# Gate and up matrices loaded in another row order, with norms that write their features to match

**Profiler page.** One profiled execution on the slowest core, in us unless ns is written; L12 is line 12 of the kernel. 1 busy time (PEld: TensorE's weight loads), 2 busy tenths in 40 slices (PEclk: granted clock), 3 DMA queues, 4 the chain that ended last, 5 costly groups with the idle time before them and its releaser, 6 DMA issues.

```text
span 847.8 us, 11278 instructions
## 1 busy us (share of the span) xinstructions
PE 789.7 (93%) x4548; PEld 464.6 (55%) x4548; DVE 271.0 (32%) x789; ACT 180.6 (21%) x453; POOL 54.4 (6%) x47
## 2 busy tenths in 40 slices
PE   6999999999999999999669999989999999999873
PEld 5888568955644344435338768554653444344331
DVE  1455765543511211111124124342631111111214
ACT  2342341522111011101012125551211110111102
POOL 1010220011100000000004000000300000000001
PEclk9999999999999999999899999999999999999978
DMA  9963253275799999999999640216999999999992
GB/s 310 385 222 130 96 173 100 100 297 178 249 383 392 393 397 392 392 396 392 392 391 382 238 151 9 91 50 242 397 397 386 397 393 392 396 393 392 391 397 89
DMA packets 110051, 248.93 MB, mean 294 GB/s; under 512 B 4968, under 2 KB 7600, under 8 KB 110000
## 3 DMA queue, kind: packets, MB, share of 16 engines
q1 hardware_dynamic: 104864, 241.18, 76.3%
q0 software_dynamic: 1456, 5.26, 1.9%
q10 hardware_dynamic: 3680, 1.77, 0.9%
HBM read 247.13 MB, written 1.06 MB: 293 GB/s over the span
## 4 chain that ended last, share of the span: by engine, by line
PE 81%; DVE 7%; DMA 5%; SPq 2%; issue 1%; ACT 1%; POOL 0%; ACTq 0%; POOLq 0%; DVEq 0%
PE bank L929 18%; PE bank L601 17%; PE bank L957 10%; PE bank L908 6%; DMA arena<-in_moe_w_down 5%; PE bank L966 4%; PE bank L1221 3%; PE bank L851 3%; SPq L504 2%; PE bank L980 2%; PE bank L923 2%; PE bank L1207 2%; PE bank L610 2%; PE bank L1173 1%; PE bank L574 1%
## 5 line engine op out<-in xcount | busy, mean ns | idle before, releaser
L1272 ACT ACTIVATE arena<-bank 128x512 f32<-128x512 f32 (+7 forms) x158 | 72.4, 463 | 505.0 <-PE bank L929 145.9
L929 PE MATMUL bank<-arena 128*64 128x512 f32 x704 | 155.3, 594 | 0.0
L601 PE MATMUL bank<-xT,arena 128*128 128x256 f32 x640 | 145.7, 386 | 1.0 <-DVE xT L1640 0.9
L601 PEld LDWEIGHTS bank<-xT,arena 128*128 128x128 f32 x640 | 122.3, 193 | 19.8 <-issue 3.1
L929 PEld LDWEIGHTS bank<-arena 128*64 128x64 f32 x704 | 49.7, 137 | 95.6 <-issue 95.3
L957 PE MATMUL bank<-arena 128*64 128x512 f32 x352 | 80.0, 596 | 0.0
L2043 DVE COPY arena<-bank 64x512 f32<-64x512 f32 x24 | 16.7, 694 | 134.4 <-PE bank L957 134.4
L908 PEld LDWEIGHTS bank<-arena,xN 128*128 128x128 f32 x448 | 53.0, 192 | 6.6 <-issue 4.8
L908 PE MATMUL bank<-arena,xN 128*128 128x128 f32 x448 | 54.4, 275 | 1.4 <-ACT arena L1272 1.4
L2267 POOL TENSOR_TENSOR xN<-xN,arena 128x512 f32<-128x512 f32 x14 | 20.1, 1448 | 542.0 <-DVE xN L1850 542.0
L980 PE MATMUL bank<-arena 128*32 128x256 f32 x512 | 35.8, 441 | 15.5 <-DMA arena<-in_moe_w_up 15.5
(11 more groups left out here) (232 smaller groups left out, 746.7 us busy)
## 6 DMA issues: line engine op xcount, KB each, us to landing
arena<-in_moe_w_gate SPq DMA_DIRECT2D x32, 2048.0 KB, 15.6
arena<-in_moe_w_up SPq DMA_DIRECT2D x32, 2048.0 KB, 17.6
arena<-in_moe_w_down SPq DMA_DIRECT2D x28, 2048.0 KB, 19.0
arena<-in_a_w_in SPq DMA_DIRECT2D x7, 2048.0 KB, 21.2
arena<-in_b_w_kv SPq DMA_DIRECT2D x4, 2048.0 KB, 20.3
arena<-in_a_w_out SPq DMA_DIRECT2D x2, 2048.0 KB, 8.1
arena<-in_moe_w_down SPq DMA_DIRECT2D x4, 1024.0 KB, 19.6
arena<-in_b_w_q SPq DMA_DIRECT2D x2, 2048.0 KB, 21.5
```

The lines of the kernel that those rows point to most:

```text
L601: last = pe.matmul(ps(name, i)[:, 0:T], slot(n)[:, kc, ct * P:(ct + 1) * P], xT[:, kc, :], start=kc == 0, stop=kc == KC - 1)
L929: last = pe.matmul(GU[par][64 * half:64 * half + 64, :], xeT[:, kc, par * CAP:(par + 1) * CAP], w[:, :, kc, 256 * half:256 * half + 256], ...
L1272: return act.activation(out_, in_, f, **kw)
```

**Starting point.**

| what | value |
|---|---|
| median of 3 runs | 852.99 us |
| profiled execution | 849.87 us (span 847.8 us) |
| TensorE products busy | 789.7 us (93%) |
| chain that ended last, TensorE | 81% of the span |
| chain, DMA (down matrices) | 5% |
| q1 (the queue of SyncE) | 104864 packets, 241.18 MB |
| HBM read | 247.13 MB |

**Reference program.**

```python
def grouped_moe(x, router_w, router_b, w_gate, w_up, w_down):
    probs = softmax(x @ router_w + router_b)
    ...                       # two experts of the best group of four, weights gate
    y = 0
    for e in range(16):       # w_gate[e], w_up[e]: 1024 x 512; w_down[e]: 512 x 1024
        h = silu(x @ w_gate[e]) * (x @ w_up[e])
        y = y + gate[..., e:e + 1] * (h @ w_down[e])
    return y

for l in range(2):
    h = mixer(l, x)           # layer 1: x @ b_w_q, x @ b_w_kv
    x = layer_norm(ALPHA * x + h, ln_w[l, 0], ln_b[l, 0])
    y = grouped_moe(x, ...)
    x = layer_norm(ALPHA * x + y, ln_w[l, 1], ln_b[l, 1])
```

**Patch.** Gate and up matrices, the query and key-value matrices and the router are read with feature 8p + j on partition p, chunk j. For the experts one partition then holds eight neighbouring rows of a matrix, one run of 16 KB; the query and key-value loads take 512 of 1024 or 2048 columns and keep runs of 2 KB. The norms 0 to 2 write xN in that order (`mixed`), the scaling, the adding of the bias and the residual products read and write it so, and turning xN into xT now waits for both halves of a norm. The norm's weights by partition (`lnc`) come by two loads in place of two loads, a transposition and a copy. In `four_lite`, `turn_lite(3)` moves ahead of `down_lite(2)`, and products of 256 columns into an unused result (`stay_warm`) are added: 2, 4 and 6 around the last experts and 2 before each last scattering.

```diff
+WARM = (2, 4, 6, 2)
+        def spread(v):
+            return v.rearrange("p (q j) -> p q j", j=KC)
+        def mixed(tt, n):
+            half = D // KC // 2
+            return xN[:, tt, :].rearrange("p (j q) -> p q j", j=KC)[:, half * n:half * n + half, :]
...
+        def w_mixed(w, c):
+            return w[:, c:c + 512].rearrange("(p k) n -> p k n", p=P)
...
-                src = w[layer, bass.ds(which[layer, e] if e >= FIXED else e, 1)].rearrange("o (k p) n -> p (o k) n", p=P)
+                src = w[layer, bass.ds(which[layer, e] if e >= FIXED else e, 1)]
+                src = src.rearrange("o (k p) n -> p (o k) n" if part == "d" else "o (p k) n -> p (o k) n", p=P)
...
-                stream(BASE_B + 3 * half, w_cols(b_w_q[0], 512 * half))
+                stream(BASE_B + 3 * half, w_mixed(b_w_q[0], 512 * half))
...
                 for i in (2 * tt, 2 * tt + 1):
                     wait_emptied(pe, ("ya", "y0", "yb")[r - 1], i)
+                for i in (2 * tt, 2 * tt + 1):
                     transposes(f"xT{r}", i, [xN[:, tt, kc * P:(kc + 1) * P] for kc in range(4 * (i % 2), 4 * (i % 2) + 4)])
...
-            filled(pe.transpose(ps("lnc")[:, 0:64], lnr[0:64, :], ident[0:64, 0:64]), "lnc")
...
                 def scatter_last(half):
+                    stay_warm(WARM[3], 5)
...
                     pe.wait_ge(s["ht_ready"], NE - 2)
+                    stay_warm(WARM[0], 5)
                     gate_up_lite(3)
                     down_lite(1)
                     turn_lite(2)
+                    turn_lite(3)
+                    pe.wait_ge(s["ht_ready"], NE)
+                    stay_warm(WARM[1], 5)
                     down_lite(2)
-                    turn_lite(3)
+                    stay_warm(WARM[2], 5)
...
-            act.dma_start(lnr[0:32, :], ln_w.rearrange("l k (t c) -> (l k t) c", c=P)).then_inc(ld_lnr, 16)
-            act.dma_start(lnr[32:64, :], ln_b.rearrange("l k (t c) -> (l k t) c", c=P)).then_inc(ld_lnr, 16)
+            for i, src in enumerate((ln_w, ln_b)):
+                act.dma_start(lnc[:, i, :, :], src.rearrange("l k (p t) -> p (l k) t", p=P)).then_inc(ld_lnc, 16)
...
-                emptied(go(xN[:, tt, 0:512], ps(y, 2 * tt)[:, :], ACT.Identity,
-                           scale=rstd[:, tt:tt + 1], bias=nmr[:, tt:tt + 1]), y, 2 * tt)
+                dst, src = (mixed(tt, 0), spread(ps(y, 2 * tt)[:, :])) if r < 3 else (xN[:, tt, 0:512], ps(y, 2 * tt)[:, :])
+                emptied(go(dst, src, ACT.Identity, scale=rstd[:, tt:tt + 1], bias=nmr[:, tt:tt + 1]), y, 2 * tt)
```

More of the change, by code:

```diff
@@ L221, in build @@
         cwr = view(13440, P)
-        lnr = view(14592, P)
         ab = tiny(TT, 16)
@@ L274, in build @@
         fill("qk2", 8, low4)
-        fill("lnc", 1, (4,))
         order.extend((("kk", 0, 5), ("kk", 2, 6)))
@@ L365, in build @@
         ld_att, ld_lnp, ld_bias, st_bias, st_out = (sem(n) for n in ("ld_att", "ld_lnp", "ld_bias", "st_bias", "st_out"))
-        ld_lnr, ld_id, ld_gates, ld_start = sem("ld_lnr"), sem("ld_id"), sem("ld_gates"), sem("ld_start")
+        ld_lnc, ld_id, ld_gates, ld_start = sem("ld_lnc"), sem("ld_id"), sem("ld_gates"), sem("ld_start")
         ld_first = sem("ld_first")
@@ L554, in _ @@
             for half in range(2):
-                stream(BASE_B + 3 * half, w_cols(b_w_q[0], 512 * half))
-                stream(BASE_B + 3 * half + 1, w_cols(b_w_kv, 512 * half))
-                stream(BASE_B + 3 * half + 2, w_cols(b_w_kv, 1024 + 512 * half))
+                stream(BASE_B + 3 * half, w_mixed(b_w_q[0], 512 * half))
+                stream(BASE_B + 3 * half + 1, w_mixed(b_w_kv, 512 * half))
+                stream(BASE_B + 3 * half + 2, w_mixed(b_w_kv, 1024 + 512 * half))
             for n in range(2):
@@ L676, in _ @@
                             sum_gates()
-            pe.wait_ge(ld_lnr, 32)
-            before_fill(pe, "lnc")
-            filled(pe.transpose(ps("lnc")[:, 0:64], lnr[0:64, :], ident[0:64, 0:64]), "lnc")
             def raw_products(name, q0, b):
@@ L832, in residual @@
                     before_fill(pe, name, i)
-                    pe.matmul(ps(name, i)[:, :], alphaI, xN[:, tt, n * 512:(n + 1) * 512], start=True, stop=alone)
+                    rows_ = mixed(tt, n) if alone else xN[:, tt, n * 512:(n + 1) * 512]
+                    pe.matmul(ps(name, i)[:, :], alphaI, rows_, start=True, stop=alone)
             def turn_heads_a(tt):
@@ L1249, in _ @@
                 tt, n = i // 2, i % 2
-                pe.matmul(ps("yb", i)[:, :], alphaI, xN[:, tt, n * 512:(n + 1) * 512], start=False, stop=False)
+                pe.matmul(ps("yb", i)[:, :], alphaI, mixed(tt, n), start=False, stop=False)
             for i in (2, 3):
@@ L1282, in _ @@
             act.dma_start(view(5120, BLK * BLK // 2), consts[:, C_START:C_ALL]).then_inc(ld_start, 16)
-            act.dma_start(lnr[0:32, :], ln_w.rearrange("l k (t c) -> (l k t) c", c=P)).then_inc(ld_lnr, 16)
-            act.dma_start(lnr[32:64, :], ln_b.rearrange("l k (t c) -> (l k t) c", c=P)).then_inc(ld_lnr, 16)
+            for i, src in enumerate((ln_w, ln_b)):
+                act.dma_start(lnc[:, i, :, :], src.rearrange("l k (p t) -> p (l k) t", p=P)).then_inc(ld_lnc, 16)
             act.dma_start(nw, a_norm_w.to_broadcast([P, P])).then_inc(ld_par, 16)
             act.dma_start(rb, router_b.rearrange("(a n) -> a n", a=1).to_broadcast([P, NE])).then_inc(ld_par, 16)
-            act.dma_start(rw[:, :, :], router_w.rearrange("(k p) n -> p k n", p=P)).then_inc(ld_par, 16)
+            act.dma_start(rw[:, :, :], router_w.rearrange("(p k) n -> p k n", p=P)).then_inc(ld_par, 16)
             for i in (0, 2):
@@ L1293, in xT_left @@
             def xT_left(r, tt):
+                act.wait_ge(ld_lnc, 32)
                 wait_full(act, f"xT{r}", 2 * tt)
@@ L1507, in experts @@
                             for j, w in enumerate((moe_w_down, moe_w_gate, moe_w_up)):
-                                act.dma_start(ovw[:, j, :].rearrange("p (k n) -> p k n", k=(FE // P, KC, KC)[j]),
-                                              w[layer, bass.ds(ei, 1)].rearrange("o (k p) n -> p (o k) n", p=P))\
+                                src = w[layer, bass.ds(ei, 1)]
+                                src = src.rearrange("o (p k) n -> p (o k) n" if j else "o (k p) n -> p (o k) n", p=P)
+                                act.dma_start(ovw[:, j, :].rearrange("p (k n) -> p k n", k=(FE // P, KC, KC)[j]), src)\
                                     .then_inc(s["o_loaded"], 16)
@@ L1637, in xT_right @@
                 i = 2 * tt + 1
+                dve.wait_ge(ld_lnc, 32)
                 wait_full(dve, f"xT{r}", i)
@@ L1709, in _ @@
                 convolve(t)
-            wait_full(dve, "lnc")
-            emptied(dve.tensor_copy(lnc, ps("lnc")[:, 0:64].rearrange("p (a b c) -> p a b c", a=2, b=4)), "lnc")
             dve.wait_ge(Sm["dm_ready"], 4)
@@ L1848, in weigh @@
                 wait_emptied(dve, y, 2 * tt + n)
-                x2 = xN[:, tt, 512 * n:512 * n + 512]
-                dve.tensor_tensor(x2, x2, lnp[:, 0, 512 * n:512 * n + 512], ALU.mult).then_inc(Sm["ln_scaled"], 1)
+                x2, by = xN[:, tt, 512 * n:512 * n + 512], lnp[:, 0, 512 * n:512 * n + 512]
+                if y != "y1":
+                    x2, by = mixed(tt, n), spread(by)
+                dve.tensor_tensor(x2, x2, by, ALU.mult).then_inc(Sm["ln_scaled"], 1)
             def layer_norm(r, y, lnp):
@@ L1871, in normalise @@
                         dve.wait_ge(Sm["ln_scale"], 2 * r + tt + 1)
-                        emptied(dve.tensor_scalar(dst, src, rstd[:, tt:tt + 1], nmr[:, tt:tt + 1], ALU.mult, ALU.add),
-                                y, 2 * tt + 1)
+                        emptied(dve.tensor_scalar(mixed(tt, 1), spread(src), rstd[:, tt:tt + 1], nmr[:, tt:tt + 1],
+                                                  ALU.mult, ALU.add), y, 2 * tt + 1)
                     else:
@@ L2096, in four_lite @@
                     turned_lite(2)
+                    turned_lite(3)
                     result_lite(2)
-                    turned_lite(3)
                     result_last(0)
@@ L2265, in layer_norm @@
                     pool.wait_ge(Sm["ln_scaled"], 4 * r + i + 1)
-                    x2 = xN[:, tt, 512 * n:512 * n + 512]
-                    pool.tensor_tensor(x2, x2, lnp[:, 1, 512 * n:512 * n + 512], ALU.add).then_inc(Sm["x_ready"], 1)
+                    x2, by = xN[:, tt, 512 * n:512 * n + 512], lnp[:, 1, 512 * n:512 * n + 512]
+                    if r < 3:
+                        x2, by = mixed(tt, n), spread(by)
+                    pool.tensor_tensor(x2, x2, by, ALU.add).then_inc(Sm["x_ready"], 1)
             pool.memset(view(15360, 32 * P), 0.0).then_inc(Sm["T_zero"], 1)
```

**After the run.** The kernel needs nearly the same time, 0.47% less.

The kernel with the change took 850.15 us in the median (848.81 to 853.09), the kernel before on the same chips 855.05 us. The ratio is 0.9953 with a 95% interval of 0.9933 to 0.9973: about 4 us faster, where 16 us were forecast. The profiled execution took a span of 847.3 us (before: 847.8 us). The traces of the two kernels differ by less than their medians: the traced execution of the kernel before took 849.87 us and so was a quick one, 5 us under the median of 855.05; that of the kernel after took 849.30 us, close to its median.

A forecast was written before the change was run, and what follows sets the result against it. The prediction took the two expert stages to be bound by loads: 853 us less 18 for the two tails plus 1.5 for strided norms and waiting for both halves, about 837 us, range 829 to 847.

The forecast's parts named there:

- Loads of 2 KB runs at 387 GB/s would go at about 430 GB/s in runs of 16 KB: Expert weight loads: about 9 ns fixed per run on each engine; an expert would cost about 14.9 us, not 15.9.
- Each expert stage would be 9 us shorter: Tails of both expert stages: loads would no longer hold up TensorE; 9 us less in layer 0, as much in layer 1.
- the forecast of 422 us: Layer 0's expert tail: the last full down matrix would land near 422 us and not 432.6.
- the forecast of 423 us: Layer 0's expert tail: TensorE's own work and the added warming products would set the end near 423 us.
- The warming products would take about 5 us in a tail: Expert tail: added warming products, about 5 us, counted with TensorE's own work in setting the end.
- Mixed, strided norm writes and the wait for both halves would cost 1 to 2 us in all: Norms and turning xN into xT: a loss of perhaps 1 to 2 us in all, entered as 1.5 in the sum.
- The other side that was named: Loads with long runs into one partition some 3% slower; with tails and strided norms about 862 us; slower had chance 0.08.

**Why the prediction was wrong.**

The main cause of the small result: long runs shortened the two expert stages by 17.6 us, as forecast, and the new feature order cost nearly as much outside them, where 1.5 us had been allowed: 17.1 us in the two traces, some 13 us by the medians, as the traced execution of the kernel before was 5 us quicker than its median. Three costs of that order were taken back with the long runs kept: the residual products and the norms walk their features by neighbours, and the norm weights are loaded after ScalarE's first copies. The kernel then took 834.17 us, 0.9734 of the kernel before (0.9675 to 0.9793), against 0.9953 for the change as made.

- *Loads of 2 KB runs at 387 GB/s would go at about 430 GB/s in runs of 16 KB.* Right: windows of 5 us with gate and up loads reach 423 to 440 GB/s, and the steady part of the stage, gate, up and down together, moved 411 GB/s in place of 393. The Trainium skill, page "DMA: Bandwidth & Descriptors", section "Specifications", gives 512 bytes as the smallest transfer for line rate; here the rate still rose from 2 KB (387 GB/s) over 4 KB (410) to 16 KB runs; the measurement decides.
- *Each expert stage would be 9 us shorter, bounded by TensorE's own work and the last down matrix at about the same time.* Right: 9.0 and 8.6 us. With the loads put back to 2 KB runs and all else kept, both stages returned to their old length (within 0.6 us) and the kernel took 865.5 us. Without the warming products the last full down matrix of layer 0 held TensorE up until 430.2 us; the forecast of 422 us plus the 7.2 us by which the stage began later there is 429.2. With them TensorE came to the down product of that matrix at 431.4 us by its own work; the forecast of 423 us plus 7.5 is 430.5. That the moved turn of the last expert was worth nothing of its own with long runs was not tried.
- *The warming products would take about 5 us in a tail.* They stand in the chain with some 8 us, but mostly where TensorE would wait: without them the stages were 1.5 and 3.1 us shorter, and the time of the kernel, 846.67 us, is not parted from that with them.
- *Mixed, strided norm writes and the wait for both halves would cost 1 to 2 us in all.* This is the step that failed. It costed the writes and left out the residual products (the products that add the old features to a result), which read xN with a stride of 512 bytes: a record, half a product in the trace, took 1041 ns in place of 592 at full clock. With these products alone walked by neighbours the kernel took 842.16 us, 0.9868 of the kernel before (0.9825 to 0.9911), against 0.9953 for the change as made, which is some 7 us. Four of them stand back to back ahead of the norm that follows the attention: 7.09 us, and 3.60 us by neighbours. The other eight stand next to the routing of the two layers. Over all traces the stretch between the expert stages was 179.8 to 183.4 us with strided residual products, 173.8 to 177.3 us without and 172.6 us in the kernel before.
- *The same step, the elementwise part.* Normalising went from 0.78 and 0.81 us to 1.22 and 1.15, scaling from 0.68 to 1.03, adding from 1.37 to 1.69. These lie on the path from the last product of the mixer to the first of the experts. Walking the norms by neighbours as well gave no further difference in time (840.56 us); the traces show normalising restored and scaling and adding not. How many of the 17 us are theirs stays open.
- *Nothing was said of the start.* By their layout the new loads of the norm weights are 1024 pieces of 32 bytes, on ScalarE's queue; the load behind them took 2.78 us to issue in place of 0.45, and the first copy for TensorE began at 14.40 us in place of 11.05. TensorE waited 5.2 us for it, and its granted clock was 0.66 in 10 to 20 us. Issued after ScalarE's first two copies, these loads left the kernel at 843.76 us, 0.9892 of the kernel before (0.9852 to 0.9931), some 5 us under the change as made. Five kernels with the early loads passed one point of layer 0's mixer at 118.9 to 123.9 us, two with the late ones at 114.6 us, the kernel before at 116.8 us. The forecast had put this term at nothing.
- *The other side that was named*, loads into one partition being slower, did not occur: such loads went faster, at 423 to 440 GB/s in place of 387. The true other side was the price of the layout in the operations that had to follow it.

On the residual products the Trainium skill bears, page "SBUF — State Buffer", section "Door 1: The DMA port swizzle": accesses that step to a new 16-byte line of SBUF pay a penalty, and four float32 values share a line. The traces agree: each of TensorE, VectorE, ScalarE and GpSimd became slower with neighbours 512 bytes apart, from 1.2 times (GpSimd, 1.69 us for 1.37) to 2.0 times (TensorE, four products in 7.09 us for 3.60). The same section says that any non-contiguous pattern in PSUM slows products much. Here it did not: products that wrote PSUM at every eighth value took 592 ns a record, as contiguous ones, and VectorE and ScalarE read it so at their old speed. The measurement decides.

What stays open: of the 7.5 us by which the first expert stage began later, 2.2 us arose before any strided operation and 5.3 us behind, and how each divides further between clock, strides and waits no run shows. With all three costs taken back the stretch between the expert stages still took 177.3 us, against 172.6 before. The wait for both halves of a norm was not tried alone.

**What to carry to other kernels.**

When a layout is changed to make loads cheaper, list every operation that reads or writes the permuted tensor, and price each by its innermost stride in SBUF, products included; the order of walking can often be turned so that the side in SBUF keeps neighbours and the side in PSUM takes the stride. Keep loads of many small pieces off a queue whose engine has the first work to do. Where loads set the end only in a tail, their gain is the time lost in that tail and no more; here it was forecast within half a microsecond a stage (9 us against 9.0 and 8.6), from the slot that frees last and from TensorE's own work.

**What the runs showed of the hardware.**

- One core loaded weights at 423 to 440 GB/s in runs of 16 KB, up to 410 in runs of 4 KB and 387 in runs of 2 KB, in windows of 5 us; the mean busy share of the 16 DMA engines was 1.03 at 410 and 1.04 at 387.
- A float32 product of 512 columns took 592 ns a record with neighbours or with runs of 64 values, 1041 ns with every value 512 bytes from the last, and four of them back to back 3.60 against 7.09 us. A stride of 32 bytes on the PSUM side cost nothing; with one SBUF operand at that stride VectorE's scaling of 128x512 values took 1.08 us against 0.68.
- Two loads of 16 KB in 512 pieces of 32 bytes each, by their layout, made the next issue on ScalarE's queue take 2.78 us; behind two loads of 16 KB in rows of 512 bytes it took 0.45 us.
- Half-clock stretches of TensorE, 1.2 GHz in place of 2.4, fell differently from kernel to kernel outside the experts: among kernels with the same code up to there, one point of the program was passed at 118.9 to 123.9 us.
